# Latent queries of a two-block network on one NeuronCore: made transposed as three fp32r products, and rotated with a second product

**Profiler page.** One profiled execution on the slowest core, in us unless ns is written; L12 is line 12 of the kernel. 1 busy time (PEld: TensorE's weight loads), 2 busy tenths in 40 slices (PEclk: granted clock), 3 DMA queues, 4 the chain that ended last, 5 costly groups with the idle time before them and its releaser, 6 DMA issues. The chain is left out here.

```text
span 3195.3 us, 40585 instructions
## 1 busy us (share of the span) xinstructions
PE 2762.5 (86%) x15482; PEld 2272.8 (71%) x15482; DVE 1191.2 (37%) x2518; ACT 985.4 (31%) x1420; POOL 373.3 (12%) x385
## 2 busy tenths in 40 slices
PE   5999799988569999999919999688897977799997
PEld 3887566678559999999817887477896763455586
DVE  4442611123223343334351240566422123555522
ACT  4223311122023443344341251232404133344531
POOL 0000300000110000000021170232210000022220
PEclk9999899999579999999959999899998888899998
DMA  3110371131079999999754391756621200000121
GB/s 90 40 47 14 125 283 40 33 106 60 3 276 339 346 347 343 341 348 346 264 180 126 114 287 42 173 144 156 137 87 47 94 20 1 4 14 15 38 93 60
DMA packets 301196, 449.07 MB, mean 141 GB/s; under 512 B 81083, under 2 KB 175035, under 8 KB 300940
## 3 DMA queue, kind: packets, MB, share of 16 engines
q1 hardware_dynamic: 258880, 324.01, 31.7%
q0 software_dynamic: 26016, 89.15, 8.2%
q10 hardware_dynamic: 16172, 34.17, 3.2%
HBM read 354.88 MB, written 92.19 MB: 140 GB/s over the span
## 5 line engine op out<-in xcount | busy, mean ns | idle before, releaser
L1280 PE MATMUL ps<-moe_xT,moe_wg 128*128 128x128 f32 x2048 | 251.4, 276 | 1.0 <-DVE moe_xT L1328 1.0
L1280 PE MATMUL ps<-moe_xT,moe_wu 128*128 128x128 f32 x2048 | 250.2, 276 | 0.0
L1280 PEld LDWEIGHTS ps<-moe_xT,moe_wg 128*128 128x128 f32 x2048 | 242.9, 193 | 3.9 <-issue 1.4
L1280 PEld LDWEIGHTS ps<-moe_xT,moe_wu 128*128 128x128 f32 x2048 | 239.6, 193 | 0.0
L155 DVE TENSOR_TENSOR moe_wd_parts<-moe_wd,moe_wd_parts 128x1024 fp32r<-128x1024 f32 x128 | 148.5, 1219 | 114.2 <-ACT moe_wd_parts L1309 114.1
L2869 PE MATMUL ps<-lattn_pT,c_v 128*65 128x512 f32 (+3 forms) x384 | 149.8, 485 | 0.0
L2912 ACT ACTIVATE lattn_pT<-ps 128x512 f32<-128x512 f32 (+1 forms) x160 | 91.9, 575 | 185.5 <-PE ps L2855 184.5
L148 PE MATMUL ps<-ab_h,abp_w 128*128 128x512 f32 x336 | 134.7, 401 | 3.5 <-DVE abp_w L155 3.5
L149 PE MATMUL ps<-ab_h,abp_w 128*128 128x512 f32 x336 | 134.3, 400 | 0.0
L150 PE MATMUL ps<-ab_h,abp_w 128*128 128x512 f32 x336 | 134.1, 399 | 0.0
L1309 ACT ACTIVATE moe_wd_parts<-moe_wd 128x1024 fp32r<-128x1024 f32 x128 | 125.6, 1048 | 8.4 <-DMA moe_wd<-in_w_e_down_dram 8.1
(11 more groups left out here) (502 smaller groups left out, 6603.6 us busy)
## 6 DMA issues: line engine op xcount, KB each, us to landing
moe_wg<-in_w_e_gate_dram SPq DMA_DIRECT2D x128, 512.0 KB, 4.9
moe_wu<-in_w_e_up_dram SPq DMA_DIRECT2D x128, 512.0 KB, 4.8
moe_wd<-in_w_e_down_dram SPq DMA_DIRECT2D x128, 512.0 KB, 10.1
y_rows<-merge_zero POOLq DMA_DIRECT2D x49, 512.0 KB
y_rows<-moe_y ACTq DMA_DIRECT2D x32, 512.0 KB, 5.6
qk_parts<-abp_high POOLq DMA_DIRECT2D x58, 256.0 KB, 12.0
qk_parts<-abp_full POOLq DMA_DIRECT2D x58, 256.0 KB, 12.1
abp_raw<-in_ab_w_in_dram SPq DMA_DIRECT2D x22, 512.0 KB, 5.0
```

What stands on the lines that cost most here:

```text
L1280: mm = pe.matmul(ps[:, which, f * P:(f + 1) * P], w[:, k, f * P:(f + 1) * P], xT[:, k, :], start=(k == 0 and f == 0), stop=(k == KT - 1), ...
```

**Old kernel.**

| what | value |
|---|---|
| time, median of 3 runs | 3198.23 us (3196.46 to 3206.92) |
| the profiled execution's own time | 3197.04 us |
| its span in the profile | 3195.3 us |
| mean granted TensorE clock over the span | 0.932 |
| TensorE busy over the span | 2762.5 us (86%) |
| VectorE / ScalarE busy over the span | 1191.2 us (37%) / 985.4 us (31%) |

**Computes.**

```python
C_HEADS, C_Q_RANK, C_KV_RANK, C_NOPE, C_ROPE, C_V = 16, 256, 128, 64, 32, 64

def rope(t, cos, sin):
    half = t.shape[-1] // 2
    t1, t2 = t[..., :half], t[..., half:]
    return jnp.concatenate([t1 * cos - t2 * sin, t1 * sin + t2 * cos], axis=-1)

def mla_layer(h, positions, w_in, q_norm, w_qb, kv_norm, w_kvb, w_out):
    c_q, c_kv, k_pe, z = jnp.split(h @ w_in, splits, axis=-1)
    q = (rmsnorm_2(c_q, q_norm) @ w_qb).reshape(b, s, C_HEADS, C_NOPE + C_ROPE)
    q_nope, q_pe = q[..., :C_NOPE], q[..., C_NOPE:]
    kv = (rmsnorm_2(c_kv, kv_norm) @ w_kvb).reshape(b, s, C_HEADS, C_NOPE + C_V)
    k_nope, v = kv[..., :C_NOPE], kv[..., C_NOPE:]
    ...
    q_pe = rope(q_pe, cos, sin)
    k_pe = rope(k_pe[:, :, None], cos, sin)[:, :, 0]
    ...
```

**Patch.** The stage makes the queries already transposed: the weights are the stationary operand and the 1024 tokens the moving one. Weight and latents are each split into a high part (rounded to fp32r) and a low part (the rest), and each fp32 product becomes three fp32r products (`multiply_split`, which other stages use already). The weight is loaded in six transfers that pick the unrotated 64 columns and the rotated 32 columns of each head apart. Two heads' unrotated columns or four heads' rotated columns make one unit of 128 output rows by 1024 tokens in two PSUM banks (12 matmuls); four units can be in flight. The rotation is q·cos + swapped(q)·sin: a second product of each group of four heads takes the weight columns with exchanged halves, and the cosine and signed-sine tables are widened by GpSimd to 128 columns and transposed once (16 transposes). VectorE multiplies both products with the tables and adds them; SyncE then moves each head's 32 rotated rows to `q` by a transfer. The values are the same fp32 products as before, four tiles of them ahead of the queries and four behind. The 128 transposes of the queries are gone. Runs of removed lines stand as "...", since the kernel before is shown above.

```diff
--- before.py
+++ after.py
@@ -2572,103 +2572,160 @@
 def latent_queries(nc, K, C, w_qb):
 
     ps, ident = K["ps"], K["ident"]
...
+    q = C["q"]
+    SLOTS = 4
     with ExitStack() as ctx:
         sc = Scope(nc, ctx, "lq")
...
+        nope_raw, rope_raw = sc.sb("nope_raw", [P, QR_T, C_HEADS // 2, P]), sc.sb("rope_raw", [P, QR_T, C_HEADS // 4, P])
+        w = sc.sb("w", [P, SLOTS, 2, QR_T, P], F32R)
+        c_high = sc.sb("c_high", [P, QR_T, S], F32R)
+        c_low = nc.alloc_sbuf_tensor_at("lq_c_low", [P, QR_T, S], F32R, offset=C["cqT_at"])
+        both = sc.sb("both", [P, 2, S])
+        tables = sc.sb("tables", [P, 2, S])
+        wide = both[:, :, :].rearrange("p a (t n) -> p a t n", n=P)
+        nope_loaded = [sc.sem(f"nope_loaded{i}") for i in range(2)]
+        rope_loaded, spread, c_made, c_split, w_made, w_split, made, act_done, dve_done, roped, rope_out = [sc.sem(n) for n in
+            ("rope_loaded", "spread", "c_made", "c_split", "w_made", "w_split", "made", "act_done", "dve_done", "roped", "rope_out")]
+
+        units = [("v", t) for t in range(4)] + [("nope", 0), ("nope", 1), ("table", 0), ("table", 1)]
+        for a in range(C_HEADS // 4):
+            units += [("rope", a), ("swap", a)]
+            if a < 3:
+                units += [("nope", 2 * a + 2), ("nope", 2 * a + 3)]
+        units += [("v", t) for t in range(4, NT)]
+        weighted = [u for u, (kind, a) in enumerate(units) if kind in ("nope", "rope", "swap")]
+        by_act = [kind in ("v", "nope") for kind, a in units]
+
+        def done_by(u):
+            return sum(by_act[v] == by_act[u] for v in range(u + 1))
+
+        def pair(u):
+            return ps[:, 2 * (u % 4):2 * (u % 4) + 2, :]
+
+        def halves(ap):
+            return ap.rearrange("p (b n) -> p b n", b=2)
+
+        heads = w_qb.rearrange("(k p) (h x) -> p k h x", p=P, x=C_QK)
         with nc.Block() as block:
             @block.sync
             def _(sp):
...
+                for i in range(2):
+                    for k in range(QR_T):
+                        sp.dma_start(nope_raw[:, k, 4 * i:4 * i + 4, :].rearrange("p j (a x) -> p (j a) x", a=2), heads[:, k, 8 * i:8 * i + 8, 0:C_NOPE]).then_inc(nope_loaded[i], 16)
+                    if i == 0:
+                        for k in range(QR_T):
+                            sp.dma_start(rope_raw[:, k, :, :].rearrange("p j (a x) -> p (j a) x", a=4), heads[:, k, :, C_NOPE:C_QK]).then_inc(rope_loaded, 16)
+                for a in range(C_HEADS // 4):
+                    sp.wait_ge(roped, a + 1)
+                    for j in range(4):
+                        sp.dma_start(q[C_NOPE:C_QK, 4 * a + j, :], both[j * C_ROPE:(j + 1) * C_ROPE, 0, :]).then_inc(rope_out, 16)
+                sp.wait_ge(rope_out, 16 * C_HEADS)
+
+            @block.gpsimd
+            def _(pool):
+                cos = C["cos"][:, :, :].rearrange("p t (a x) -> p t a x", a=1).to_broadcast([P, NT, P // ROPE_HALF, ROPE_HALF])
+                sin = C["sin"][:, :, :].rearrange("p t (a x) -> p t a x", a=1).to_broadcast([P, NT, P // C_ROPE, ROPE_HALF])
+                turned = wide[:, 1, :, :].rearrange("p t (a b x) -> p t a b x", b=2, x=ROPE_HALF)
+                pool.tensor_copy(wide[:, 0, :, :].rearrange("p t (a x) -> p t a x", x=ROPE_HALF), cos).then_inc(spread, 1)
+                pool.tensor_scalar(turned[:, :, :, 0, :], sin, -1.0, None, ALU.mult).then_inc(spread, 1)
+                pool.tensor_copy(turned[:, :, :, 1, :], sin).then_inc(spread, 1)
 
             @block.tensor
             def _(pe):
...
                 wv = C["wkv"][:, :].rearrange("p (h x) -> p h x", x=C_NOPE + C_V)
...
+                for u, (kind, a) in enumerate(units):
+                    if u >= 4:
+                        pe.wait_ge(act_done if by_act[u - 4] else dve_done, done_by(u - 4))
+                    if kind == "v":
+                        for n in range(2):
+                            mm = pe.matmul(pair(u)[:, n, :], C["ckvT"][:, a * P:(a + 1) * P], wv[:, 8 * n:8 * n + 8, C_NOPE:], start=True, stop=True)
+                    elif kind == "table":
+                        pe.wait_ge(spread, 3)
+                        for t in range(NT):
+                            mm = pe.transpose(pair(u)[:, t // 4, (t % 4) * P:(t % 4 + 1) * P], wide[:, a, t, :], ident[:, :])
+                    else:
+                        m = weighted.index(u)
+                        s = m % SLOTS
+                        pe.wait_ge(w_split, m + 1)
+                        pe.wait_ge(c_split, QR_T)
+                        for half in range(NH):
+                            cols = slice(half * HALF, (half + 1) * HALF)
+                            for k in range(QR_T):
+                                mm = multiply_split(pe, pair(u)[:, half, :], (w[:, s, 0, k, :], w[:, s, 1, k, :]), (c_high[:, k, cols], c_low[:, k, cols]),
+                                                    k == 0, k == QR_T - 1)
+                    mm.then_inc(made, 1)
+
+            def parts_of(m, part):
+                kind, a = units[weighted[m]]
+                dst = w[:, m % SLOTS, part, :, :]
+                if kind == "nope":
+                    return [(dst, nope_raw[:, :, a, :])]
+                if kind == "rope":
+                    return [(dst, rope_raw[:, :, a, :])]
+                dst, src = [x.rearrange("p k (h b x) -> p k h b x", b=2, x=ROPE_HALF) for x in (dst, rope_raw[:, :, a, :])]
+                return [(dst[:, k, :, b, :], src[:, k, :, 1 - b, :]) for k in range(QR_T) for b in range(2)]
 
             @block.scalar
             def _(act):
...
+                def high(m):
+                    kind, a = units[weighted[m]]
+                    if kind == "nope":
+                        act.wait_ge(nope_loaded[a // 4], 16 * QR_T)
+                    else:
+                        act.wait_ge(rope_loaded, 16 * QR_T)
+                    if m >= SLOTS:
+                        act.wait_ge(made, weighted[m - SLOTS] + 1)
+                    for dst, src in parts_of(m, 0):
+                        i = act.activation(dst, src, ACT.Copy)
+                    i.then_inc(w_made, 1)
+
+                for k in range(QR_T):
+                    act.activation(c_high[:, k, :], C["cqT"][:, k, :], ACT.Copy).then_inc(c_made, 1)
+                for m in range(SLOTS):
+                    high(m)
+                for u, (kind, a) in enumerate(units):
+                    if by_act[u]:
+                        act.wait_ge(made, u + 1)
+                        if kind == "v":
+                            i = act.activation(C["v"][:, a, :, 0:C_V].rearrange("p (b h) e -> p b h e", b=2), pair(u).rearrange("p b (h e) -> p b h e", e=C_V), ACT.Copy)
+                        else:
+                            act.activation(halves(q[0:C_NOPE, 2 * a, :]), pair(u)[0:C_NOPE, :, :], ACT.Copy)
+                            i = act.activation(halves(q[0:C_NOPE, 2 * a + 1, :]), pair(u)[C_NOPE:2 * C_NOPE, :, :], ACT.Copy)
+                        i.then_inc(act_done, 1)
+                    if u in weighted and weighted.index(u) + SLOTS < len(weighted):
+                        high(weighted.index(u) + SLOTS)
 
             @block.vector
             def _(dve):
...
+                def low(m):
+                    dve.wait_ge(w_made, m + 1)
+                    for (dst, src), (high, src) in zip(parts_of(m, 1), parts_of(m, 0)):
+                        i = low_part(dve, dst, src, high)
+                    i.then_inc(w_split, 1)
+
+                for k in range(QR_T):
+                    dve.wait_ge(c_made, k + 1)
+                    low_part(dve, c_low[:, k, :], C["cqT"][:, k, :], c_high[:, k, :]).then_inc(c_split, 1)
+                for m in range(SLOTS):
+                    low(m)
+                for u, (kind, a) in enumerate(units):
+                    if not by_act[u]:
+                        dve.wait_ge(made, u + 1)
+                        if kind == "table":
+                            dve.tensor_copy(halves(tables[:, a, :]), pair(u)).then_inc(dve_done, 1)
+                        elif kind == "rope":
+                            dve.wait_ge(dve_done, 2 * a + 2)
+                            if a:
+                                dve.wait_ge(rope_out, 64 * a)
+                            dve.tensor_tensor(halves(both[:, 0, :]), pair(u), halves(tables[:, 0, :]), ALU.mult).then_inc(dve_done, 1)
+                        else:
+                            if a:
+                                dve.wait_ge(roped, a)
+                            dve.tensor_tensor(halves(both[:, 1, :]), pair(u), halves(tables[:, 1, :]), ALU.mult).then_inc(dve_done, 1)
+                            dve.wait_ge(dve_done, 2 * a + 4)
+                            dve.tensor_tensor(both[:, 0, :], both[:, 0, :], both[:, 1, :], ALU.add).then_inc(roped, 1)
+                    if u in weighted and weighted.index(u) + SLOTS < len(weighted):
+                        low(weighted.index(u) + SLOTS)
 
 
```

(20 more changed lines are left out.)

**Forecast.** The prediction took the stage as bound by TensorE and what it waits for; ending at 2673 instead of 2709 saves 36 us, less 3 given back, for 3165 us, 8 times in 10 between 3150 and 3182.

**After the run.** Faster: a run takes 1.4% less time than it did.

The changed kernel takes 3156.92 us (median; 3146.74 to 3163.38) against 3202.57 us for the kernel before in the same comparison: a ratio of 0.9856, 95% interval 0.983 to 0.9882, or 1.4% faster; the medians differ by 45.7 us, the ends of the interval by 38 and 54. The prediction said 3165 us, 3150 to 3182, and faster.

A forecast was written before the change was run, and what follows sets the result against it.

The forecast's parts named there:

- The products become no cheaper: Query products on TensorE: 192 fp32r matmuls need 43 us at full clock, against 41 us for the old fp32 ones.
- What goes is the transposes and the waits: On TensorE in the changed stage: the 128 transposes and the waits go, so it runs almost without a stop.
- The sum: Stage timeline: first query product at 2617, products 48 us, table transposes 2, end part 6; end 2673 instead of 2709, saving 36.
- 3 given back: Next stage: 3 us of the 36 us saved are given back for what a different start does to it.
- The start: Stage start: TensorE does four value tiles, then waits for the rotated columns; transfer issued at 2601.6, first query product at 2617.
- The clock: Query products on TensorE: 43 us at full clock become 48 at a clock near 0.9.
- The end: Stage end: the last value tiles with the last rotation and its transfers take 6 us.

**Why the prediction was right.**

The change makes the kernel 1.4% faster (3156.92 us against 3202.57, ratio 0.983 to 0.9882), and the main cause is that TensorE no longer stands waiting inside the stage of the latent queries (27.6 us without work before, 2.1 after), which fell from 108.2 to 64.3 us. The largest part was one wait: VectorE copied the first half of a tile's transposes out of PSUM only behind the six operations of the next tile's rotation, and TensorE stood 2.5 us for it in each of seven tiles. Putting that copy ahead of the rotation, in the old kernel and with nothing else changed, took the stage to 84.0 us: 24.2 of the 43.9 us, of which 18.9 are the shorter waits and 5.1 the half-clock spells of TensorE behind three of them. Leaving out the transposes and their copies altogether, with all the old fp32 products kept, took it to 69.3 us: 14.7 more. The last 5.0 us are a balance: against that kernel the changed one no longer stands 6.2 us for the load of the weights, which the first values now cover, and waits 1.6 us less at the end of the stage, but its stream of work on TensorE is 2.8 us longer. With the values put last again the changed stage was 4.1 us longer. The three steps were measured in different kernels and are not a strict sum.

Point by point:

- "The products become no cheaper": right. The old query products needed 96 x 0.43 = 41 us at full clock, the new ones 43.6 us, or 45.5 with the table transposes (2620.0 to 2665.5). The fp32r form pays for the second product: with fp32 in its place the changed stage took 75.7 us, and thinning the second product by 40 matmuls saved 8.5 us, so that in full it costs about 10 us (8.5 x 48 / 40, an estimate).
- "What goes is the transposes and the waits": right, and it was the ground of the forecast. The prediction did not look into why the waits were there. The row that says it was in the trace (the copy on VectorE, started right behind the rotation), and it would have told that more than half of the gain needs no new products.
- The sum was 36 us less 3 given back, 33 in all; the stage gave 43.9 and nothing came back. Three terms were mis-sized. The start: TensorE was to do its first values, then wait for the rotated columns, and begin the first query product 15.4 us behind the first transfer. It came after 10.0. The rotated columns were there 7.0 us after their issue, while TensorE was still at the values, and it waited only 0.2 us, for a copy of ScalarE. The clock: 43 us of products were raised to 48 "at a clock near 0.9", but the 0.89 of the old stage was made in the main by its start behind the load and by its own waits; with the values ahead and no waits the products ran at 1.00 and took 43.6. The end: 6 us were given and 8.9 measured, 7.0 of them the last values. An fp32 matmul of 512 columns stands in the trace as two records of 0.43 us, and the prediction took one record for a matmul, so it had half the time of the values: 7 us for all of them where 32 records make 13.7. The 41 us of the old query products came out right by luck, since there are 48 such matmuls and the 96 were records too. The three terms come to 5.4 + 4.4 less 2.9 = 6.9 us of the 7.9 between 36 and 43.9; most of the rest is the old end, 2709.8 where the sum had 2709.
- The 3 us given back in the next stage had no row behind them. From the attention's first product to the end both kernels take 485.5 us.
- The time came nearer than the gain: 3165 us was counted from a time before of 3198.2, and in the comparison the kernel before took 3202.6. Against the 45.7 us between the medians, the forecast gain of 33 was 13 short.

The step that a better reader would have taken further is the clock. The granted clock of a stretch was used as a property of the stage, when here it followed how TensorE was fed: with two matmuls that nobody reads put into each wait of the old kernel, the mean over three stretches of 12 us went from 0.86 to 1.00, and the stage was 7.1 us shorter although it did more work (one trace of each). The Trainium skill has this in "TensorE: Matmul & The Clock Gate", section "A second HAM failure mode: psum-queue depth-cycling", where, in a kernel of bf16 matmuls, short idle times between groups of matmuls, from going round the PSUM banks, make the clock go up and down. This case's trace agrees: a tile's products took 6.7 to 7.0 us right behind three of the waits of 2.5 us, against 5.3 behind three others.

**What to carry to other kernels.**

Before replacing the arithmetic of a stage, ask of each wait of the bounding engine what stood ahead of the releasing instruction in its own queue; here moving one copy ahead of work that nobody waited for yet was worth 24 of 44 us. Do not carry the old mean clock over to the new schedule: where the change removes idle time on TensorE, full clock is the better guess (43.6 us of products here, where the old mean gave 48), except behind a pause such as the start of this stage, whose first 5.3 us ran at half clock in the changed kernel too. Count the low-clock spells among what the waits cost. When splitting into three fp32r products is weighed against fp32, compare the number of products too: 192 fp32r matmuls took 43.6 us here, 48 fp32 ones 41.

**What the runs showed of the hardware.**

- Behind waits of 2.5 us, once in a tile of 11.3 us, TensorE fell to half clock (1.2 GHz) now and then: in the products behind three of the seven waits, with records 0.86 us apart for a few microseconds, which cost 1.7 us each time, and in the last transposes behind the seventh. Not every such wait did it. With the waits filled or the copy put first, the clock stayed at 2.4 GHz from tile to tile; with the copy first the last transposes, with waits of 1.6 and 0.9 us between them, still ended at half clock (eight in 1.91 us instead of 1.05).
- An fp32 matmul of 512 columns takes 0.86 us in a steady stream and shows as two records (96 for 48 matmuls); an fp32r one takes 0.227 us and shows as one (192 for 192), and so does an fp32 transpose of 128 by 96 (128 for 128). The Trainium skill, in "FP8 and Floating Point Precision", section "TensorE Precision Notes", gives fp32 four passes through the array; 0.86 / 0.227 = 3.8 agrees.
- The same 1.5 MB of weights took 6.6 us from its issue as one transfer of whole rows (272 packets, 238 GB/s) and about 9.6 us as pieces of 128 and 256 bytes in six transfers (8288 packets, 159 GB/s over the first 9.9 us): thirty times the packets for one and a half times the time.
- Two VectorE subtractions of 128x1024 took 1.62 us each at the start of the changed stage, where the same shape mostly takes 1.22 us elsewhere. GpSimd was copying the tables at that time, but it was through at 2613.3, and the second subtraction (2612.7 to 2614.4) took as long as the first. The reason stays open; no run tested it, and it is off the critical path.
